# Compression steps that run on across sequences, and prompt rows prepared inside the sample stage

### What is the reference?

```python
def _compress(kv, w1, pe, w2):                    # cached keys and values -> compressed blocks
    ch = kv.reshape(B, n_str, CMP_STRIDE, 2, KV_HEADS, HEAD_DIM)
    pre = 0.0
    for m in range(span):                         # span 2: a block of 32 positions is two strides of 16
        sl = slice(m * CMP_STRIDE, (m + 1) * CMP_STRIDE)
        a = einsum('bnjkgd,jkdh->bnkgh', ch, w1[sl]) + einsum('jkd,jkdh->kh', pe[sl], w1[sl])[:, None, :]
        pre = pre + a[:, m:m + n_cmp]
    return einsum('bnkgh,khd->bnkgd', gelu(pre), w2)

def _out(x, pool_o, zp, nsa_o, zn, gate, gn_pool, gn_nsa, w_out):
    m = concatenate([_rmsnorm(pool_o, gn_pool) * silu(zp), _rmsnorm(nsa_o, gn_nsa) * silu(zn)], -1)
    return x + gate[:, None, :] * (m @ w_out)     # then the final _rmsnorm
```

### Which lines change?

The steps of all sequences get one running number; the step that turns the next rows is issued ahead of the step that multiplies, also where the next rows belong to the next sequence. The three banks are copied out on their own (`copy_sums` for two, `copy_first` for the third), the addition and the GELU come one and two steps later, and `second_layer` sits in the fifth slot; that of the last sequence lies among the transposes of x. The loops are unrolled. In the sample stage the pooling of the prompt rows and their squares are made ahead of the first sequence, the roots in the first, and the SiLU of all z, the mixing, the transposes and their scaled copies in the last. The tiles of z are spread in another way over the sequences. The gate is spread between the first and the second tile of the output projection, and the sample rows are prepared between the later ones. The core of the diff, additions and their surroundings:

```diff
...
+        Z_LEAD = 1
...
+            for slot, some in ((z_first, b < DB - 1), (z_split, b < DB - 1), (z_end, b in (1, 2, 4, 5, 6))):
+                slot.append([k] if some else [])
+                k += some
...
+            def turn_step(n):
+                b, s = divmod(n, JP)
+                if s == 0:
+                    pe.wait_ge(cache_in[b % 2], b // 2 * 16 + 16)
+                for j in range(2):
+                    if 2 * n + j >= 3:
+                        pe.wait_ge(pairs_out[1 - j], n + j + 1)
+                    for c in range(KV // P):
+                        last = pe.transpose(ps[:, (2 * n + j) % 3, c * P:(c + 1) * P],
+                                            caches[b % 2][:, 2 * s + j, c * P:(c + 1) * P], ident[:])
+                    last.then_inc(pairs_turned[j], 1)
+            def add_step(n):
+                b, s = divmod(n, JP)
+                if b == 0:
+                    pe.wait_ge(w_both_made, s + 1)
+                for j in range(2):
+                    pe.wait_ge(pairs_out[j], n + 3)
+                odd, steps = xt[n % NXT][:, :, 1], xd[n % 2]
+                for w, bank, x, width in ((w_both[:, s], 4, odd, NCE), (w1[:, s], 3, steps[:, 0], NCE),
+                                          (w1[:, JP + s], 5, steps[:, 1], NCE - 1)):
+                    if bank != 4:
+                        pe.wait_ge(steps_made, 2 * n + (bank - 3) // 2 + 1)
+                    if s == 0 and b >= 1:
+                        if bank == 3:
+                            pe.wait_ge(first_out, b)
+                        else:
+                            pe.wait_ge(both_out, 2 * b - (bank == 4))
+                    for k in range(2):
+                        out = ps[:, bank, k * G * NCE:(k + 1) * G * NCE].rearrange("p (g n) -> p g n", g=G)[:, :, 0:width]
+                        last = pe.matmul(out, w[:, k, :], x[:, k * G:(k + 1) * G, 0:width], start=(s == 0 and k == 0),
+                                         stop=(s == JP - 1), skip_group_check=True)
+                    if bank == 5:
                         last.then_inc(pairs_used, 1)
+                    elif s == JP - 1:
+                        last.then_inc(sum_done, 1)
             n_ada = 3 * D // 512
             assert n_ada == 6
             pe.wait_ge(ident_made, 1)
             pe.wait_ge(phi_in, 16 * 4)
...
+            for n in range(JP):
+                turn_step(n)
+                if n:
+                    add_step(n - 1)
+            add_step(JP - 1)
             for e in range(2):
                 pe.wait_ge(pairs_out[e], JP + 2)
...
+                    turn_ada()
+                turn_step(n)
+                if n > JP:
+                    add_step(n - 1)
+                if s == 4:
+                    if b == 3:
+                        pe.wait_ge(ada_made, 1)
+                    second_layer(b - 1)
+            add_step(NSTEP - 1)
             for e in range(2):
...
+                pe.wait_ge(pairs_out[e], NSTEP + 2)
             pe.wait_ge(xhat_made, 1)
...
+                if n == 4:
+                    second_layer(DB - 1)
                 for c in range(4):
                     ch = half * 4 + c
                     last = pe.transpose(ps[:, 1 + n % 4, c * rows:(c + 1) * rows],
...
+            for t in range(NT):
+                for m in range(PW // P):
+                    at0 = t % 2 * PW + m * P
+                    last = pe.matmul(ps[:, 5 + t // 2 * 2, at0:at0 + P], uT[:, m, t * P:(t + 1) * P], pool_bd[:, m, :],
+                                     start=True, stop=True)
+                if t % 2:
+                    last.then_inc(pool_values, 1)
...
+            def turn_mixed(t, half):
+                k = 2 * t + half
+                pe.wait_ge(mixed_made, t + 1)
+                if k >= 1:
+                    pe.wait_ge(mixT_made[1 - half], (k + 1) // 2)
+                for c in range(4):
+                    ch = half * 4 + c
+                    last = pe.transpose(ps[:, 6, c * P:(c + 1) * P], z_gate[:, t, ch * P:(ch + 1) * P], ident[:])
+                last.then_inc(mixed_turned, 1)
...
+                for k in z_first[b]:
                     gate_steps(k, 0, KC)
+                if b == DB - 1:
+                    pe.wait_ge(z_out, NZ)
+                    turn_mixed(0, 0)
                 for c in range(NCH):
                     turn_sample(b, c)
                     if c < NCH - 1:
                         for k in z_split[b]:
                             gate_steps(k, 2 * c, 2 * c + 2)
+                        if b == DB - 1:
+                            turn_mixed((c + 1) // 2, (c + 1) % 2)
                     if c >= 1:
...
+                    gate_steps(k, 0, KC)
                 sample_values(b, NCH - 1)
+            for k in range(5, 2 * NT):
+                turn_mixed(k // 2, k % 2)
+            pe.wait_ge(w_o_in, 32)
+            def project(t):
+                rows = P if t < NT else NS
+                for half in range(2):
+                    pe.wait_ge(mixT_made[half], t + 1)
+                if t >= 2:
+                    pe.wait_ge(y_sum, t - 1)
+                for half in range(2):
+                    for c in range(KC):
+                        last = pe.matmul(ps[0:rows, 1 + t % 2 * 2 + half, :], mixT[t][:, c, 0:rows],
+                                         w_o[c // 6][:, c % 6, half * 512:(half + 1) * 512], start=(c == 0), stop=(c == KC - 1))
+                last.then_inc(projected, 1)
+            project(0)
             pe.wait_ge(gate_copied, 1)
...
+            pe.wait_ge(out_made, DB)
+            for k, banks in enumerate(((5, 7), (0, 6))):
+                if k:
+                    pe.wait_ge(mixT_made[1], NT)
+                for n in range(2):
...
+                    last = pe.matmul(ps[0:parts, banks[n], :], sel[:], gate_bc[:, n * 512:(n + 1) * 512], start=True, stop=True)
+                last.then_inc(gate_spread, 1)
+            project(1)
+            pe.wait_ge(gate_made, 1)
+            for m in range(PW // P):
+                last = pe.matmul(ps[0:NS, 0, m * P:(m + 1) * P], mix_seq[:, m, :], pool_bd[:, m, :], start=True, stop=True)
+            last.then_inc(pool_values, 1)
+            project(2)
+            pe.wait_ge(new_mixed, 1)
+            for half in range(2):
+                for c in range(4):
+                    ch = half * 4 + c
+                    last = pe.transpose(ps[:, 5 + half, c * NS:(c + 1) * NS], z_gate[0:NS, NT, ch * P:(ch + 1) * P], ident[0:NS, 0:NS])
+                last.then_inc(mixed_turned, 1)
+            project(3)
+            project(4)
...
+            def copy_sums(b):
+                act.wait_ge(sum_done, 2 * b + 1)
+                if b >= 1:
                     act.wait_ge(sums_made, b)
+                    act.wait_ge(comp_sum, b)
                 act.copy(both_sums[:].rearrange("p k g n -> p (k g n)"), ps[:, 4, 0:2 * G * NCE]).then_inc(both_out, 1)
...
+                act.wait_ge(pairs_used, (b + 1) * JP + NXT)
+                third = ps[:, 5, 0:2 * G * NCE].rearrange("p (k g n) -> p k g n", k=2, g=G)
+                act.copy(hid[:, :, :, 1:NC:2], third[:, :, :, 0:NCE - 1]).then_inc(both_out, 1)
+            def gelu(b):
+                if b == 0:
                     act.wait_ge(pe_bias_made, 1)
                 act.wait_ge(sums_made, b + 1)
                 for k in range(2):
                     rows = hid[:, k].rearrange("p g n -> p (g n)")
...
+                    act.activation(rows, rows, ACT.Gelu_apprx_tanh, bias=pe_bias[:, k:k + 1]).then_inc(hidden, 1)
...
+            for n in range(JP, NSTEP):
+                b, s = divmod(n, JP)
+                if n in ADA_AT:
+                    copy_ada(ADA_AT[n])
+                copy_pairs(act, act.copy, 0, n)
+                if s == 0 and b >= 2:
+                    copy_sums(b - 1)
+                if s == 2:
+                    gelu(b - 1)
+                if s == 4:
+                    copy_values(b - 1)
...
+            for t in range(NT):
+                act.wait_ge(pool_values, 2)
+                pooled = ps[:, 5 + t // 2 * 2, t % 2 * PW:(t % 2 + 1) * PW]
+                own_step.done(act.activation(osq_early[:, 0:PW], pooled, ACT.Square, accum_out=ostat[:, t, 0:1]))
+                last = act.copy(pooled_rows[:, t, :], pooled)
+            own_step.done(last)
+            act.sem_inc(pool_copied, 1)
             for k in range(Z_LEAD):
                 copy_gate(k)
+            for t in range(NT):
+                own_step.done(act.activation(osq_early[:], nsa[:, t, :], ACT.Square, accum_out=ostat[:, t, 1:2]))
+            act.sem_inc(osums, 1)
...
+                if b == DB - 1:
+                    act.wait_ge(z_out, NZ)
+                    for t in range(NT + 1):
+                        rows = P if t < NT else NS
+                        act.activation(z_gate[0:rows, t, :], z_gate[0:rows, t, :], ACT.Silu).then_inc(silu_z, 1)
...
+                if b == DB - 1:
+                    turned_scaled(0)
...
```

(198 more changed lines are left out.)

265 lines of the change are left out of this document (78 added, 187 removed).

### What does the profiler show before the change?

How to read it: one execution, slowest core, us unless ns; L and a number is a source line. 1 busy time by engine, 2 the same in 40 slices (tenths; PEclk the granted TensorE clock), 3 DMA queues, 4 the chain that set the end, 5 groups by cost and what they waited for, 6 DMA issues and landing times.

```text
span 873.6 us, 15511 instructions
## 1 busy us (share of the span) xinstructions
PE 774.7 (89%) x6221; PEld 563.5 (65%) x6221; DVE 417.8 (48%) x926; ACT 284.8 (33%) x764; POOL 109.7 (13%) x178
## 2 busy tenths in 40 slices
PE   0989998888997999899978789899999999869995
PEld 0947898888885677775555566666666666545441
DVE  0835277667674135302346456656444444423523
ACT  0434323333333000110025456564333333462211
POOL 2300600000000000000039411112022111000000
PEclk9999799999998999689997899999999999968998
DMA  9998812333000023201044820001276766410121
GB/s 240 351 352 294 313 51 95 144 144 144 0 0 1 2 88 85 73 9 72 1 154 214 340 78 2 2 1 40 82 243 226 244 241 220 171 59 1 48 85 36
DMA packets 37522, 107.99 MB, mean 124 GB/s; under 512 B 5715, under 2 KB 21122, under 8 KB 36307
## 3 DMA queue, kind: packets, MB, share of 16 engines
q1 hardware_dynamic: 31699, 56.77, 19.7%
q0 software_dynamic: 5760, 50.33, 15.3%
HBM read 101.80 MB, written 11.55 MB: 130 GB/s over the span
## 4 chain that ended last, share of the span: by engine, by line
PE 59%; DVE 7%; ACT 4%; issue 2%; another core or an unknown queue 1%; ACTq 0%; DVEq 0%
PE ps L1352 8%; PE ps L1049 8%; PE ps L1047 7%; PE ps L1198 5%; PE ps L1103 3%; PE ps L1152 3%; PE ps L1279 3%; PE ps L1263 2%; PE ps L1127 2%; PE ps L1211 2%; PE ps L902 2%; PE ps L1016 2%; PE ps L1224 1%; DVE top L1950 1%; ACT probs L1541 1%
## 5 line engine op out<-in xcount | busy, mean ns | idle before, releaser
L902 PE MATMUL ps<-xd,w 128*128 128x192 f32 (+1 forms) x512 | 99.6, 340 | 0.3
L902 PEld LDWEIGHTS ps<-xd,w 128*128 128x128 f32 x512 | 90.2, 201 | 1.4 <-DVE xd L1687 0.9
L881 PE MATMUL ps<-ident,cache 128*128 128x128 f32 x384 | 57.0, 289 | 32.7 <-DMA w<-in_phi_w 19.0
L881 PEld LDWEIGHTS ps<-ident,cache 128*128 128x128 f32 x384 | 48.6, 150 | 39.1 <-issue 22.5
L1352 PE MATMUL ps<-w_o,mixT 128*128 128x512 f32 (+1 forms) x160 | 70.2, 597 | 0.0
L1049 PE MATMUL ps<-wcols,hT 128*128 128x384 f32 (+1 forms) x192 | 68.2, 516 | 2.1 <-issue 2.1
L1362 ACT COPY xt<-ps 64x384 f32<-64x384 f32 x64 | 30.1, 471 | 117.4 <-PE ps L881 116.3
L1198 PE MATMUL ps<-zw,hT 128*128 128x256 f32 x256 | 65.2, 395 | 3.1 <-ACT z_gate L1576 2.2
L1047 PE MATMUL ps<-hT,wcols 128*128 128x288 f32 x256 | 63.4, 410 | 0.0
L1362 DVE COPY xt<-ps 64x384 f32<-64x384 f32 x64 | 35.3, 551 | 52.5 <-PE ps L881 51.9
L1871 DVE TENSOR_REDUCE peak<-ps 128x2 f32<-128x256 f32 (+3 forms) x48 | 39.5, 823 | 40.4 <-PE ps L1106 36.0
(11 more groups left out here) (312 smaller groups left out, 1190.2 us busy)
## 6 DMA issues: line engine op xcount, KB each, us to landing
wcols<-in_w_ada SPq DMA_DIRECT2D x6, 2048.0 KB, 10.3
win_rows<-in_state_win_kv SPq DMA_DIRECT2D x8, 768.0 KB
out<-in_state_win_kv SPq DMA_DIRECT2D x1, 6048.0 KB
zw<-in_w_in SPq DMA_DIRECT2D x4, 1024.0 KB, 6.0
wcols<-in_w_in SPq DMA_DIRECT2D x2, 1536.0 KB, 10.0
w_o<-in_w_out SPq DMA_DIRECT2D x1, 3072.0 KB, 11.4
w<-in_phi_w SPq DMA_DIRECT2D x4, 512.0 KB, 9.0
x_rows<-in_x_prompt SPq DMA_DIRECT2D x1, 2048.0 KB, 16.5
```

Source lines behind the costliest of these rows:

```text
L881: last = pe.transpose(ps[:, tile % 3, c * P:(c + 1) * P], caches[u][:, 2 * s + j, c * P:(c + 1) * P], ident[:])
L902: last = pe.matmul(out, w[:, k, :], x[:, k * G:(k + 1) * G, 0:width], start=(s == 1 and k == 0), stop=(s == JP), skip_group_check=True)
```

### How long did it take before?

| | before |
|---|---|
| median of 3 runs (lowest to highest), us | 867.73 (865.11 to 871.21) |
| profiled execution: its own time / its span, us | 875.32 / 873.6 |
| mean granted TensorE clock | 0.938 |
| TensorE matmul, weight load busy | 774.7 us (89%), 563.5 us (65%) |
| VectorE, ScalarE, GpSimd busy | 417.8 us (48%), 284.8 us (33%), 109.7 us (13%) |
| compression, about 20 to 268 us; sample stage, about 606 to 771 us | |

### Did it help?

New time over old: 0.968, so faster.

The kernel after takes 841.46 us (median of 4 runs, 836.62 to 842.07) against 867.49 us before (4 runs): a ratio of 0.968, 95% interval 0.963 to 0.973, or 26 us less. The profiled execution of after took 842.07 us with a span of 840.3 us.

The account below looks back on a forecast made before the run. TensorE was taken to set the pace in both changed stages. From 867.7 us, 28 us for six borders, 4 us for the compression's end and 8 us before the output projection were subtracted, giving 828 us, range 816 to 843 us.

Parts of the forecast that it names:

- A border costs 4.7 us: Compression, between two sequences: 26.96 us from gather to gather against 22.3 us of TensorE work, so 4.7 us are lost.
- Copies of the sums fit into spare time of scalar and vector engine: Compression, where steps run on over the border: the copies of the sums find spare time on both engines.
- the way to the slower side: Compression: copies delay the differences, 48 steps take 3.4 us instead of 2.60, 38 us; about 880 us, chance 0.02.
- Six borders in full, 28 us: Compression: running on over the border acts in full on six borders between sequences, saving 28 us.
- About 4 us at the end of the stage: End of the compression: the last layer hides under the transposes of x, worth about 4 us, estimated from one border.
- 8 us gained of the 20.6 us between the sample stage and the projection: Tail, before the output projection: most work moves into the sample stage, but only 8 of 20.6 us are kept.
- All else that moves: Pooling, squares and the gate's tiles: they find idle engines or keep their size, so no time was counted.
- The last sequence takes in the SiLU: Sample stage, last sequence: it takes in the SiLU calls, 3.9 us for four of the five, limiting the tail's gain.
- the compression's two terms: Compression: 28 us saved at six borders and about 4 us at the end of the stage.
- the tail's own term: Between sample work and output projection: 8 us kept of the 20.6 us.

### Why was the prediction right in direction and range, and 13 us too low?

The forecast was 828 us, between 816 and 843; 841.46 us was measured, which is 26 us less than before and close to the upper end of the range. **The main cause of the gain is the border between two sequences of the compression, which no longer stops TensorE: sequences follow each other every 22.38 us instead of 26.96.** With the compression's half of the change alone the kernel takes 840.44 us against 866.63 us, ratio 0.969 (0.966 to 0.973); with the half in the sample stage and the tail alone 867.95 us, ratio 1.000 (0.998 to 1.003). With TensorE made to wait again, ahead of each sequence's first product, for the added sums of the one before, the changed kernel takes 880.26 us: all of the gain is gone, and some 13 us more, in part because the changed kernel adds these sums later than the kernel before did (27.94 us from sequence to sequence against 26.96).

- *A border costs 4.7 us, since the sums, their addition and the GELU stand ahead of the next copies; steps now run on over it at 2.60 us.* Right, in the number and in the reason. Sequences came 26.96 us apart and now come 22.38 us apart, 4.6 us less. The pause itself is only a part of that: in the kernel before TensorE stood 2.63 us for copies behind the GELU, then eight matmul instructions took 2.87 us instead of 1.45 and six transposes 1.23 instead of 0.82, and the granted clock around the border was 0.86, where it is now 1.00. With a wait put in at the border of the changed kernel (3.69 us) the same eight instructions take 2.75 us at a granted clock of 0.72 around it. The Trainium skill, page "TensorE: Matmul & The Clock Gate", Part 1 ("The HAM clock gate"), says that the clock is throttled by default and that activity releases it; the traces agree in that the clock is lower behind each of these pauses. The change pays twice, for the wait and for the slow stretch behind it.
- *Copies of the sums fit into spare time of scalar and vector engine.* Right: the step around the border stays at 2.60 us, so the way to the slower side, copies that delay the differences, did not come about.
- *Six borders in full, 28 us.* A little too much. Five gave 4.6 us each, 23 us. The first, where the adaLN blocks run between the steps, gave 2.2 us in one pair of traces, but executions differ there by 2 to 3 us. With these blocks placed earlier the wait for their weights went away and the time did not change (839.93 us); what limits this border stays open.
- *About 4 us at the end of the stage.* About 2 us: from the eighth gather to the input projection the kernel with the new compression takes 59.3 us and the one with the old 70.5, 11.2 us less, and 9.2 of these are two more borders.
- *8 us gained of the 20.6 us between the sample stage and the projection.* Nearly right: 11.2 us were saved from the last sequence's maxima to the projection, and the projection takes 4.4 us longer, with the spreading of the gate (3.77 us) in its middle and at a granted clock of 0.96 instead of 0.99. That leaves 6.8 us.
- *All else that moves (pooling, squares, the gate's tiles) finds idle engines or keeps its size.* This is the step that failed, for the gate's tiles: it put at nothing what cost 6.4 us. One tile's work moved from ahead of the first sequence's maxima, where TensorE's time on tiles fell from 7.62 to 3.90 us, into the first six sequences, where it rose from 53.85 to 57.68. The stretch ahead became 2.6 us shorter, but the six sequences 7.1 us longer: TensorE has this tile to do there, and in two of the six it stands 1.99 us for the exponentials, because a short tile of 64 rows alone is left to fill that time. A second tile (1.86 us) had run in the pause of the last sequence's maxima, where it cost nothing; in the sequence before, where it went, it costs 1.9 us. So 9.0 us are lost and 2.6 gained, which takes up the 6.8 us of the tail, and the half is worth nothing.
- *The last sequence takes in the SiLU.* It does, but this is no price: with the five calls left out the kernel takes 841.52 us, the same. The calls run beside the scores and maxima.

So of the 13 us by which the forecast was too low, some 6 lie in the compression's two terms (28 + 4 forecast, 26 measured) and some 8 in the rest (8 forecast, none measured): about 1 of them in the tail's own term, and over 6 in the moved tiles.

### What carries over to other kernels?

Where a pipeline drains at the end of each outer pass, price the drain by the distance of a once-per-pass event (here the gather) less the steps it holds, and issue the next pass's first steps ahead of the last pass's closing work; the clock that falls behind a pause is part of the price. Work moved into an earlier stage is free only in that stage's pauses: count the busy time of the limiting engine in each stretch before and after, since a tile that leaves a pause and enters a full stretch costs its whole length, and a slot left with a short tile alone lets the engine stand. A chain of waits that runs through an engine by a hair names no saving; only taking the work out shows it.

### What did the runs show of the hardware?

A change of ScalarE's function table cost 1.28 us and no more: in the trace of after the copy ahead of the load ends at 726.71 us, the load begins at 726.73, and the SiLU starts at 728.02 us, as the load ends. The Trainium skill, page "ScalarE: Activation LUTs", section "What ACT_TABLE_LOAD costs", gives about 1.28 us for the load, which agrees, and a drain of about 1.38 us beside it, which does not show here.

Executions of the same code differed by 2 to 3 us inside the stretch with the adaLN blocks: the fifth gather came at 126.43 and 124.46 us in two kernels with the old compression, and at 125.48 and 122.26 us in two with the new one. A difference of that size between two traces is no finding.
